# Weight matrices of a hybrid decoder layer laid out in tile order before the launch

## The edit

The host lays out w_up1, w_up2, the convolution and gate columns of w_in, w_co and w_ao unit by unit, in the order in which a unit stands in its slot: one row of 8192 (up, gate), 12288 (convolution) or 2048 (w_co, w_ao) float32 for each partition. w_up is padded with zeros from 43 to 44 column blocks, so the last unit is loaded whole. A unit of a ring slot is loaded by 2 DMAs in place of 8 (up, gate) or 12 (convolution), each over pieces of 2048 float32; w_co and w_ao still take one DMA each. The q, k, v columns become a matrix of their own and keep the form of their load; w_dn and w_o stay as they were. Nothing else in the program changes.

```diff
--- before.py
+++ after.py
@@ -187,9 +187,10 @@
 
     xh = din("xh", [128, D]); xm = din("xm", [1024, D]); xs = din("xs", [16, D])
     sconv = din("sconv", [8, 1024]); ck = din("ck", [4, 128, 256]); cv = din("cv", [4, 128, 256])
-    w_up = [din("w_up1", [D, 2 * DFF]), din("w_up2", [D, 2 * DFF])]
+    w_upt = [din("w_up1t", [22, 128, 8192]), din("w_up2t", [22, 128, 8192])]
     w_dn = [din("w_dn1", [DFF, D]), din("w_dn2", [DFF, D])]
-    w_in = din("w_in", [D, DIN]); w_co = din("w_co", [1024, D]); w_ao = din("w_ao", [1024, D])
+    w_qkv = din("w_qkv", [D, 1536]); w_convt = din("w_convt", [4, 128, 12288]); w_gatet = din("w_gatet", [8, 128, 8192])
+    w_cot = din("w_cot", [8, 128, 2048]); w_aot = din("w_aot", [8, 128, 2048])
     w_o = din("w_o", [D, D])
     gtab_d = din("gtab", [128, 48]); qg_d = din("qg", [1, 64]); kg_d = din("kg", [1, 64])
     cw_d = din("cw", [128, 24]); sinks_d = din("sinks", [1, 16])
@@ -277,12 +278,9 @@
     S.add("dve", lambda e: e.memset(ones[:], 1.0), writes=[("ones",)])
     S.add("act", lambda e: e.activation(out=est[:], in_=est[:], func=AF.Exp), reads=[("tab",)], writes=[("est",)])
 
-    w_up_v = [w.rearrange("(k p) c -> p k c", p=128) for w in w_up]
     w_dn_v = [w.rearrange("(c p) n -> p c n", p=128) for w in w_dn]
-    w_in_v = w_in.rearrange("(k p) c -> p k c", p=128)
+    w_qkv_v = w_qkv.rearrange("(k p) c -> p k c", p=128)
     w_o_v = w_o.rearrange("(c p) n -> p c n", p=128)
-    w_co_v = w_co.rearrange("(c p) n -> p c n", p=128)
-    w_ao_v = w_ao.rearrange("(c p) n -> p c n", p=128)
 
     def xk(lt):
         return [("x", lt, 0), ("x", lt, 1)]
@@ -377,16 +375,12 @@
             return [e.dma_start(out=Wd[:, j:j + 1, :], in_=src_v[:, c0 + j:c0 + j + 1, :]) for j in range(ng)]
         S.add("pool", f, writes=[("R", wslot)], ndma=ng, stream=("R", wslot), nobar=True)
 
-    def load_wpair(src_v, colA, colB, ncols, wslot, extra=()):
+    def load_wpair(src_t, u, wslot, extra=()):
         def f(e):
-            Wv = ring[:, wslot, :].rearrange("p (a k c) -> p a k c", a=2, k=16)
-            r = []
-            for part, cb_ in ((0, colA), (1, colB)):
-                for kq in range(4):
-                    r.append(e.dma_start(out=Wv[:, part, kq * 4:kq * 4 + 4, 0:ncols],
-                                         in_=src_v[:, kq * 4:kq * 4 + 4, cb_:cb_ + ncols]))
-            return r
-        S.add("pool", f, reads=list(extra), writes=[("R", wslot)], ndma=8, stream=("R", wslot), nobar=True)
+            dst = ring[:, wslot, :].rearrange("p (a n) -> p a n", n=2048)
+            src = src_t[u].rearrange("p (a n) -> p a n", n=2048)
+            return [e.dma_start(out=dst[:, 0:2, :], in_=src[:, 0:2, :]), e.dma_start(out=dst[:, 2:4, :], in_=src[:, 2:4, :])]
+        S.add("pool", f, reads=list(extra), writes=[("R", wslot)], ndma=2, stream=("R", wslot), nobar=True)
 
     def emit_ffn(fi, tiles, col_lo, col_hi):
         slices = split2(col_lo, col_hi)
@@ -394,8 +388,7 @@
         ngroups = (NCH + 3) // 4
 
         def ld_unit(u):
-            nchk = units[u][1]
-            load_wpair(w_up_v[fi], 256 * u, DFF + 256 * u, 128 * nchk, u % 2)
+            load_wpair(w_upt[fi], u, u % 2)
 
         def ld_group(gi):
             ng = min(4, NCH - 4 * gi)
@@ -472,20 +465,18 @@
           stop_at("ffn1")
 
           def ld_gate(u, extra=()):
-              load_wpair(w_in_v, 4608 + 256 * u, 6656 + 256 * u, 256, u % 2, extra=extra)
+              load_wpair(w_gatet, u, u % 2, extra=extra)
               ws = u % 2
 
               def f(e, u=u, ws=ws):
-                  co = wca[:, ws, 0:2048].rearrange("p (c n) -> p c n", n=256)
-                  ao = wca[:, ws, 2048:4096].rearrange("p (c n) -> p c n", n=256)
-                  return [e.dma_start(out=co, in_=w_co_v[:, :, 256 * u:256 * u + 256]),
-                          e.dma_start(out=ao, in_=w_ao_v[:, :, 256 * u:256 * u + 256])]
+                  return [e.dma_start(out=wca[:, ws, 0:2048], in_=w_cot[u]),
+                          e.dma_start(out=wca[:, ws, 2048:4096], in_=w_aot[u])]
               S.add("pool", f, reads=list(extra), writes=[("wca", ws)], ndma=2, stream=("wca", ws))
           Rflat = ring[:].rearrange("p s n -> p (s n)")
           Wqkv = Rflat[:, 0:24576].rearrange("p (k c) -> p k c", c=1536)
 
           def ld_qkv(e):
-              return [e.dma_start(out=Wqkv[:, kq * 4:kq * 4 + 4, :], in_=w_in_v[:, kq * 4:kq * 4 + 4, 3072:4608])
+              return [e.dma_start(out=Wqkv[:, kq * 4:kq * 4 + 4, :], in_=w_qkv_v[:, kq * 4:kq * 4 + 4, :])
                       for kq in range(4)]
           S.add("pool", ld_qkv, writes=[("R", 0), ("R", 1), ("R", 2)], ndma=4, stream="qkv", nobar=True)
           rqkv = [("R", 0), ("R", 1), ("R", 2)]
@@ -765,15 +756,11 @@
           def ld_conv(cu):
               ss = cu % 2
 
-              def f(e, cu=cu):
-                  Wc = conv_w(cu)
-                  r = []
-                  for part in range(3):
-                      for kq in range(4):
-                          r.append(e.dma_start(out=Wc[:, part, kq * 4:kq * 4 + 4, :],
-                                               in_=w_in_v[:, kq * 4:kq * 4 + 4, part * 1024 + cu * 256:part * 1024 + (cu + 1) * 256]))
-                  return r
-              S.add("pool", f, writes=[("R", 2 * ss), ("R", 2 * ss + 1)], ndma=12, stream=("RS", ss), nobar=True)
+              def f(e, cu=cu, ss=ss):
+                  dst = Rflat[:, ss * 16384:ss * 16384 + 12288].rearrange("p (a n) -> p a n", n=2048)
+                  src = w_convt[cu].rearrange("p (a n) -> p a n", n=2048)
+                  return [e.dma_start(out=dst[:, 0:3, :], in_=src[:, 0:3, :]), e.dma_start(out=dst[:, 3:6, :], in_=src[:, 3:6, :])]
+              S.add("pool", f, writes=[("R", 2 * ss), ("R", 2 * ss + 1)], ndma=2, stream=("RS", ss), nobar=True)
 
           t0_ = tiles[0]
           for n in ([0, 1, 2] if t0_["full"] else [2]):
@@ -1016,9 +1003,20 @@
     gt = lambda g: f(g).reshape(16, 128).T
     gtab = np.ascontiguousarray(np.concatenate([gt(ffn1_norm[0]), gt(mix_norm[0]), gt(ffn2_norm[0])], axis=1))
     cw = np.ascontiguousarray(f(conv_w)[0].reshape(3, 8, 128).transpose(2, 1, 0).reshape(128, 24))
+    wi = f(w_in)[0]
+
+    def tile_up(w):
+        wp = np.zeros((16, 128, 2, 22 * 256), np.float32)
+        wp[:, :, :, :DFF] = f(w)[0].reshape(16, 128, 2, DFF)
+        return np.ascontiguousarray(wp.reshape(16, 128, 2, 22, 256).transpose(3, 1, 2, 0, 4).reshape(22, 128, 8192))
+
+    w_convt = np.ascontiguousarray(wi[:, 0:3072].reshape(16, 128, 3, 4, 256).transpose(3, 1, 2, 0, 4).reshape(4, 128, 12288))
+    w_gatet = np.ascontiguousarray(wi[:, 4608:8704].reshape(16, 128, 2, 8, 256).transpose(3, 1, 2, 0, 4).reshape(8, 128, 8192))
+    tile_c = lambda w: np.ascontiguousarray(f(w)[0].reshape(8, 128, 8, 256).transpose(2, 1, 0, 3).reshape(8, 128, 2048))
     shared = {
-        "w_up1": f(ffn1_w_up)[0], "w_dn1": f(ffn1_w_down)[0], "w_up2": f(ffn2_w_up)[0], "w_dn2": f(ffn2_w_down)[0],
-        "w_in": f(w_in)[0], "w_co": f(w_conv_out)[0], "w_ao": f(w_attn_out)[0], "w_o": f(w_o)[0],
+        "w_up1t": tile_up(ffn1_w_up), "w_dn1": f(ffn1_w_down)[0], "w_up2t": tile_up(ffn2_w_up), "w_dn2": f(ffn2_w_down)[0],
+        "w_qkv": np.ascontiguousarray(wi[:, 3072:4608]), "w_convt": w_convt, "w_gatet": w_gatet,
+        "w_cot": tile_c(w_conv_out), "w_aot": tile_c(w_attn_out), "w_o": f(w_o)[0],
         "gtab": gtab, "qg": f(q_norm).reshape(1, 64), "kg": f(k_norm).reshape(1, 64), "cw": cw,
         "sinks": f(attn_sinks).reshape(1, 16), "maskP": mP, "maskC": mC, "ident": np.eye(128, dtype=np.float32),
     }
```

## What the kernel has to compute

```python
D_MODEL = 2048; D_CONV = 1024; Q_DIM = 1024; KV_DIM = 256; D_FF = 5504
D_IN = 3 * D_CONV + Q_DIM + 2 * KV_DIM + 2 * D_MODEL      # 8704

def half_ffn(x, g, w_up, w_down):
    h = rms_norm(x, g)
    gate, up = jnp.split(h @ w_up, 2, axis=-1)
    return x + 0.5 * ((jax.nn.silu(gate) * up) @ w_down)

def layer_forward(...):
    x = half_ffn(x, g_ffn1, w_up1, w_down1)
    h = rms_norm(x, g_mix)
    xc, bg, cg, q, k, v, gate_c, gate_a = project(h, w_in, q_g, k_g)       # one h @ w_in, split by columns
    conv_out, new_conv = short_conv(xc, bg, cg, conv_prefix, conv_w, w_conv_out)
    attn, new_k, new_v = attend(q, k, v)                                   # window of 128
    attn_out = attn @ w_attn_out
    x = x + (gate_c * conv_out + gate_a * attn_out) @ w_o
    x = half_ffn(x, g_ffn2, w_up2, w_down2)
    return x, new_conv, new_k, new_v
```

## Where the time went without the edit

| | us |
|---|---|
| time, median of 2 runs (lowest, highest) | 3496.83 (3424.45, 3569.21) |
| the profiled execution's own time | 3424.9 |
| its span, slowest of 8 cores | 3423.3 |
| TensorE matmuls, busy | 3005.3 (88%) |
| VectorE, busy | 1228.8 (36%) |
| GpSimd, busy | 898.6 (26%) |
| packets of the queue of GpSimd's DMAs, share of 16 DMA engines | 83.0% |
| DMA packets, and those under 2 KB among them | 562673, 529466 |

### One profiled run, no edit

One profiled execution on the slowest core, in us unless ns is written; L12 is line 12 of the kernel. 1 busy time (PEld: TensorE's weight loads), 2 busy tenths in 40 slices (PEclk: granted clock), 3 DMA queues, 4 the chain that ended last, 5 costly groups with the idle time before them and its releaser, 6 DMA issues.

```text
span 3423.3 us, 54026 instructions; the slowest of 8 cores (3375.7 to 3423.3 us)
## 1 busy us (share of the span) xinstructions
PE 3005.3 (88%) x21648; PEld 2126.0 (62%) x21648; DVE 1228.8 (36%) x1701; ACT 407.3 (12%) x780; POOL 898.6 (26%) x1257
## 2 busy tenths in 40 slices
PE   5999999564978989999789999955587998999999
PEld 3666666332766857777566777623376666766666
DVE  3323323455222253333343333346522234233333
ACT  2000000132110110000010000014201101100000
POOL 2232221002253233333223332200223332232331
PEclk9999999775989989999889999977678998999999
DMA  9988986506699799999899999650449995899995
GB/s 170 125 119 122 123 121 80 98 1 74 75 146 152 98 144 152 153 152 155 152 170 132 143 134 138 82 108 1 60 60 118 155 148 83 122 132 141 133 139 107
DMA packets 562673, 403.58 MB, mean 118 GB/s; under 512 B 36506, under 2 KB 529466, under 8 KB 559692
## 3 DMA queue, kind: packets, MB, share of 16 engines
q0 software_dynamic: 557392, 375.73, 83.0%
q1 hardware_dynamic: 5036, 24.40, 2.0%
HBM read 766.85 MB, written 9.87 MB: 227 GB/s over the span
## 4 chain that ended last, share of the span: by engine, by line
PE 80%; DMA 9%; DVE 7%; issue 2%; ACT 1%; POOL 1%; SPq 0%; DVEq 0%; ACTq 0%; POOLq 0%
PE ps L421 38%; PE ps L364 23%; PE ps L928 6%; DMA ring<-w_in 4%; PE ps L840 4%; DMA T<-w_ao 3%; PE ps L524 3%; PE ps L922 2%; PE ps L933 1%; DVE T L673 1%; PE ps L335 1%; DVE ring L316 1%; DVE T L668 1%; POOL ring L773 1%; DVE T L641 1%
## 5 line engine op out<-in xcount | busy, mean ns | idle before, releaser
L421 PE MATMUL ps<-hT,ring 128*128 128x264 bf16 (+2 forms) x11008 | 1305.6, 282 | 0.5 <-DVE hT L339 0.3
L421 PEld LDWEIGHTS ps<-hT,ring 128*128 128x128 bf16 x11008 | 1077.4, 98 | 231.6 <-issue 9.7
L364 PE MATMUL ps<-ring,actT 128*128 128x512 bf16 (+1 forms) x3844 | 843.2, 379 | 2.9 <-DVE x_sb L369 2.9
L386 POOL DMA_DIRECT2D ring<-w_up x704 | 523.3, 781 | 943.2 <-PE ps L421 548.2
L369 DVE SCALAR_TENSOR_TENSOR x_sb<-ps,x_sb 128x1024 f32<-128x1024 f32 (+1 forms) x490 | 599.5, 1223 | 272.3 <-PE ps L364 265.0
L364 PEld LDWEIGHTS ps<-ring,actT 128*128 128x128 bf16 (+1 forms) x3844 | 367.1, 97 | 460.0 <-issue 93.7
L427 DVE TENSOR_TENSOR actT<-sg,ps 128x264 bf16<-128x264 f32 (+2 forms) x344 | 152.0, 442 | 1123.9 <-PE ps L421 999.4
L425 ACT ACTIVATE sg<-ps 128x264 f32<-128x264 f32 (+2 forms) x344 | 137.9, 401 | 1799.0 <-PE ps L421 1799.0
L928 PE MATMUL ps<-hT,ring 128*128 128x256 bf16 (+1 forms) x2048 | 242.6, 278 | 0.0
L377 POOL DMA_DIRECT2D ring<-w_dn x172 | 92.7, 562 | 503.5 <-PE ps L421 476.5
L928 PEld LDWEIGHTS ps<-hT,ring 128*128 128x128 bf16 x2048 | 203.0, 99 | 29.7
(11 more groups left out here) (113 smaller groups left out, 1243.4 us busy)
## 6 DMA issues: line engine op xcount, KB each, us to landing
ring<-w_up POOLq DMA_DIRECT2D x672, 256.0 KB, 9.1
ring<-w_dn POOLq DMA_DIRECT2D x172, 512.0 KB, 11.0
ring<-w_in POOLq DMA_DIRECT2D x224, 256.0 KB, 11.6
ring<-w_o POOLq DMA_DIRECT2D x32, 512.0 KB, 35.8
ring<-w_in POOLq DMA_DIRECT2D x8, 1536.0 KB, 27.7
x_sb<-xm SPq DMA_DIRECT2D x8, 1024.0 KB, 18.8
T<-w_co POOLq DMA_DIRECT2D x16, 512.0 KB, 16.3
T<-w_ao POOLq DMA_DIRECT2D x16, 512.0 KB, 20.1
```

The lines of the kernel that those rows point to most:

```text
L364: S.add("pe", lambda e, R=R, col0=col0, cl=cl, n=n, half=half, b0=b0, Wd=Wd, nloc=nloc: e.matmul(bank(b0 + n, rows=R), lhsT=actT[:, cl, co ...
L386: r.append(e.dma_start(out=Wv[:, part, kq * 4:kq * 4 + 4, 0:ncols], in_=src_v[:, kq * 4:kq * 4 + 4, cb_:cb_ + ncols]))
L421: S.add("pe", lambda e, part=part, bk=bk, k=k, cl=cl, a=a, b=b, n=n, Wv=Wv: e.matmul(bank(bk, n=n), lhsT=Wv[:, part, k, cl * 128:(cl + 1) ...
```

## A guess before measuring

The prediction took TensorE to bound most of the run and transfers the convolution and gate stages; 72 us of waits and some 18 us of clock made about 90 us off 3424, so 3335 us, range 3285 to 3420.

## Measured

New time over old: 0.9959, so close to no change.

The kernel with the weights in tile order took 3413.69 us (median of 26 runs), the kernel before 3443.87 us (median of 24). The medians hold runs that one disturbed die lengthened; the ratio of the undisturbed runs is 0.9959, 95% interval 0.9944 to 0.9973. So the kernel became faster by 0.4%, about 14 us, where 90 us were forecast; the profiled executions agree (3424.9 us before, 3410.8 us after; spans 3423.3 and 3409.3 us).

A forecast was written before the change was run, and what follows sets the result against it.

The forecast's parts named there:

- Attention, norms and the q, k, v load are untouched.: Whole kernel: these parts were taken as unchanged, and the sum carried no term for them.
- sentence on the other side: Pass starts: long packets crowd out loads of x, gate stages stay at about 150 GB/s; kernel then takes about 3440 us.
- 92 us of waits for w_ao, the barrier after attention and w_in: Convolution and gates: PE's waits of 53.2, 26.4 and 12.4 us; about 20 us remain, 72 us go.
- 1.65 times per byte: Weight loads: long-run rate, from a 512 KB w_dn transfer in 11.0 us against a 256 KB w_up one in 9.1 us.
- TensorE bounds the FFN: First FFN stretch, 60 to 480 us: PE busy all 420 us at DMA share 0.93, so faster transfers gain nothing.
- Convolution and gates were bound by their loads: Convolution and gate stages: transfers are the limit, DMA share 1.19 and 1.13, PE idle 32.6 and 24.6 us.
- clock gain: Gate stretches, 350 us at clock 0.90 and 0.93: TensorE no longer starving holds full clock, some 18 us back.

## Afterwards

### Why the prediction was right and wrong

Forecast: 3335 us, 90 us less than the 3424 of the kernel before, so faster by over 2%. Measured: 3410.8 us in the profiled execution, 14 us less, 0.4%. Of the 76 us between the two, 41 were lost at the two pass starts, 28 are waits that stayed, and the rest was counted on the clock.

**The main cause of the measured outcome**: the long weight packets of the up projections delay the loads of x at the start of each pass, and that takes back 41 of the 55 us that the change gains elsewhere. x and the small tables travel on another queue than the weights, over the same 16 DMA engines, and between 15 and 30 us of the run the two queues moved 323 and 322 packets: one for one. At the second start, from 1695 to 1710 us, they moved 356 and 353, and in the kernel before 609 and 608. With weight packets of 0.5 KB x loses little by that; with packets of 7.4 KB its tiles land after a median of 39.5 us instead of 18.8, and TensorE's waits for the norm at the two pass starts grow from 54.8 to 94.0 us. Tiling the up projections alone made the kernel slower (ratio 1.0148, 1.006 to 1.0236); tiling all but them made it 2% faster (0.9795, 0.9682 to 0.9908); holding the opening weight loads until x had landed, with everything tiled, recovered 42 us (0.9783, 0.9717 to 0.9848). With the up projections in 1 KB runs but only two DMAs a unit, and the rest tiled, the first FFN matmul started at 55.0 us, with eight DMAs a unit at 56.6, in the changed kernel at 79.2; so it is the length of the packets and not the number of issues.

This turn-taking is stated by the Trainium skill, page "DMA: Bandwidth & Descriptors", section "Queues, rings and completion order": each engine goes round the queues it has work for and changes over only at packet ends. The trace agrees in these counts, 322 packets beside 323 and 608 beside 609, and less well from 15 to 30 us of the kernel before, with 1041 weight packets beside 676. A packet on that page can hold several descriptors; whether the profile's packets are the same thing, no run here shows.

**The step that failed**: "Attention, norms and the q, k, v load are untouched." The instructions of the norms are, but not when their input arrives: the first FFN matmul came 20.4 us later at the start, and 21.0 us later at the change of passes, 41 us that the sum put at nothing. The prediction did name this in its sentence on the other side, long packets that crowd out the loads of x, and priced the case at 3440 us; yet the sum carried no term for it. The two waits were there to be seen in the trace before, at the two pass starts, together 54.8 us long and held by loads that share the DMA engines with the weights. A transfer that a change speeds up has neighbours, and these had nothing to gain.

**The term that was mis-sized**: of the 92 us of waits for w_ao, the barrier after attention and w_in, 20 were to remain; 48.4 remain (27.9, 20.5 and 0), so 43.6 us were gained instead of 72. The rate was taken from two landing times of other matrices, 1.65 times per byte. The load that TensorE waited for did not land sooner at all: w_ao took a median of 20.1 us before and 23.0 after, and the one that opens the first gate stage 21.7 and 21.4. The wait for that one fell all the same, from 20.4 to 14.9 us, and what shortened ahead of it are GpSimd's issues: from the first issue of the gate unit to that of w_ao it took 6.8 us with eight DMAs a unit (943.78 to 950.59 us) and 1.6 us with two (948.57 to 950.20 us). No run tests this apart from the layout. In the gate stretch, where the DMA engines are full before and after (share 1.19, then 1.02), the bandwidth rose from 153 to 168 GB/s, by 1.10. And the 27.9 us still waited for w_ao are few long waits, the longest 14.9 us, and the 20.5 us a single one, for a convolution load. That such a wait would go with an earlier issue was not tried.

**Right**: TensorE bounds the FFN, and the fall of the DMA share there from 0.93 to 0.74 gave nothing. Convolution and gates were bound by their loads, and they are where the gain came from: with them alone tiled the kernel took 3373.2 us. The granted clock of the gate stretches rose from 0.90 and 0.93 to 0.94 and 0.97, not to full. Of the 55 us gained outside the two starts, 43.6 are the waits; the other 12 hold this clock gain, for which 18 us had been counted, and 4 us of two shorter waits (for ck and for the barrier ahead of attention, 34.6 to 30.7 us). No run separates them; TensorE's busy time over the whole run fell from 3005.3 to 2999.0 us.

### What to carry to other kernels

A faster transfer is worth something only in the stage that waits for it, so lay out in long runs the weights of the stages whose waits name them, and leave the others until a wait asks for it. Before packets are made longer on one queue, look for the loads on other queues that someone waits for, small tables and activations above all: if they share the engines packet by packet, as here, their bandwidth falls with the length of the neighbour's packets. Two remedies did equally well here: to issue the prefetch only when the load that is needed first has landed (3368.35 us against 3410.8), or to leave the up projections in their old layout (3373.2 us). And a rate read off one matrix's landing times is not that of another: look at the landing of the very load that is waited for.

### What the runs showed of the hardware that was not expected

Two queues with work for the same DMA engines shared them by packets and not by bytes: in 15 us they moved 322 and 323 at 2.38 MB and 0.03 MB, and in another stretch, with short weight packets, 608 and 609 at 0.30 MB and 4.44 MB. The counts were not equal everywhere: from 15 to 30 us of the kernel before they were 1041 and 676. A small table of 64 KB landed 8.7 us after its issue with the weights held back, 15.1 us beside short weight packets and 33.6 us beside long ones.

Cheaper transfers did not show as bandwidth where TensorE sets the pace: over the same 2717 matmuls of the first FFN the rate was 124 GB/s before and 121 GB/s after, at a DMA share of 0.93 and 0.74. Where the engines were full, in the first gate stretch, it rose from 153 to 168 GB/s.
